# Diffusion backbone on eight cores: conv taps set ahead of the recurrence, one square in four on ScalarE, other Fourier evictions, and another order of loads and norms at the start

## What was changed

- Start of layer 0: SyncE holds quarters 2 and 3 of x back until the fourth ada_w slab has landed. VectorE squares x in place of ScalarE. Only quarters 0 and 1 are squared ahead of the adaLN product and normed right behind it; TensorE then runs their y groups and x_r groups, with the square sums of quarters 2 and 3 between them. The second y slab and the first x_r slab get places of their own, so that GpSimd asks for them with no wait.
- Convolution: the diagonal matrices of heads 1 to 3 get places of their own and are written in the first stage of the layer; only the edge copies stay in the recurrence, without the two memsets.
- Recurrence: in step 3 of heads 0 to 2, a squared is computed by ScalarE, as head 3 already has it in all steps.
- Fourier: the evictions of the first two "b" stages and the first "c" stage are all on ScalarE; the later ones stay shared.

```diff
--- before.py
+++ after.py
@@ -236,8 +237,8 @@
 
         if name in ("y0", "y1"):
             return self.Xb[:, (name == "y1") * 4096:(name == "y1") * 4096 + n]
-        if name == "yl0":
-            return self.wb(B_A, n)
+        if name in ("yl0", "yl1", "xl0"):
+            return self.wb({"yl0": B_A, "yl1": B_OM, "xl0": B_OM + 8192}[name], n)
         if name in ("xr0", "xr1"):
             o = 8192 + (name == "xr1") * 4096
...
@@ -262,6 +263,12 @@
 
         return self.wb(B_RAW + cc * 4160, 8 * SEGP).rearrange("p (s t) -> p s t", s=8)
 
+    def tap(self, hd, cc, k):
+        if hd == 0:
+            return self.diag[:, cc, k, :]
+        o = 1024 + (((hd - 1) * 2 + cc) * 4 + k) * 128
+        return self.Xb[:, o:o + 128]
+
     def conv(self, hd, cc, lo, hi):
         return self.wb((B_CONV1 if hd % 2 else B_CONV0) + cc * 4096 + lo * 2, hi - lo)
...
@@ -326,7 +333,11 @@
 
 
 def y_slot(l, i):
-    return "yl0" if l == 0 and i == 0 else "y%d" % i
+    return ("y%d" if l else "yl%d") % i
+
+
+def xr_slot(l, hd):
+    return "xl0" if l == 0 and hd == 0 else "xr%d" % (hd % 2)
 
 
...
+    def opening(self):
+
+        p = self.p
+        for q in range(2):
+            self.eight_squares(q)
+        g = self.hold(("mod", -1), 5, p.s_dve, 1 + 4 * L)
         for gi in range(4):
             self.landed(("ada", gi), "ring%d" % gi)
             w = p.slot("ring%d" % gi)
@@ -460,17 +491,25 @@
                     c0 = k * QW + (j - gi * 4) * 128
                     ins = self.mm(g.b, w[:, c0:c0 + 128], p.csb[:, k:k + 1], k == 0, k == 7, j, j + 1)
             ins.then_inc(p.s_ada0, 1)
-        for q in range(NQ):
+        for c in range(8):
+            if c % 4 == 0:
+                self.landed(("y", 0, c // 4), y_slot(0, c // 4))
+            for q in range(2):
+                self.y_group(0, c, q, LOW)
+        self.landed(("xr", 0, 0), xr_slot(0, 0))
+        for cc in range(2):
+            self.eight_squares(2 + cc)
+            for q in range(2):
+                self.xr_group(0, 0, cc, q, LOW)
+        for q in (2, 3):
             for c in range(8):
-                self.square(0, q, c)
-        for l in range(L):
-            self.first(l)
-            self.recurrence(l)
-            self.fourier(l)
-            self.merge(l)
-            self.out_proj(l)
-            self.ffn(l)
-        self.squares(0)
+                self.y_group(0, c, q, LOW)
+            for cc in range(2):
+                self.xr_group(0, 0, cc, q, LOW)
+
+    def eight_squares(self, q):
+        for c in range(8):
+            self.square(0, q, c)
 
...
@@ -510,10 +549,11 @@
 
     def conv_group(self, l, hd, cc, q, among):
         p = self.p
-        self.pe.wait_ge(p.s_pad, (l * 8 + hd * 2 + cc) * 8 + 8)
+        self.pe.wait_ge(p.s_taps, (l * 8 + hd * 2 + cc) * 4 + 4)
+        self.pe.wait_ge(p.s_pad, pads_at(l, hd * 2 + cc))
         g = self.bank(("conv", l, hd, cc, q), among)
         for k in range(4):
-            ins = self.mm(g.b, p.diag[:, cc, k, :], p.raw(cc)[:, 2 * q:2 * q + 2, k:k + SEGW], k == 0, k == 3)
+            ins = self.mm(g.b, p.tap(hd, cc, k), p.raw(cc)[:, 2 * q:2 * q + 2, k:k + SEGW], k == 0, k == 3)
...
@@ -772,13 +813,30 @@
             sp = p.der[:, l * ND + D_KKH:l * ND + D_KKH + 16]
             self.act.wait_ge(p.s_lam, l + 1)
             act.activation(out=sp, in_=sp, func=AF.Ln, bias=p.onet[:]).then_inc(p.s_lam, 1)
-        for q in range(NQ):
-            self.act.wait_ge(p.s_x[q], 16)
+        self.std(0, 0)
+        self.std(0, 1)
+        for q in range(2):
             for c in range(8):
-                self.square(c, q)
-            if q:
-                self.norm(0, q - 1)
-        self.norm(0, 3)
+                self.modulate(0, q, c)
+        for c in range(8):
+            for q in range(2):
+                self.gelu(0, c, q)
+        self.std(0, 2)
+        for c in range(8):
+            self.modulate(0, 2, c)
+        for cc in range(2):
+            for q in range(2):
+                self.xr(0, 0, cc, q)
+        self.std(0, 3)
+        for c in range(8):
+            self.modulate(0, 3, c)
+            self.gelu(0, c, 2)
+        self.xr(0, 0, 0, 2)
+        self.xr(0, 0, 1, 2)
+        for c in range(8):
+            self.gelu(0, c, 3)
+        self.xr(0, 0, 0, 3)
+        self.xr(0, 0, 1, 3)
         for l in range(L):
             self.first(l)
...
@@ -884,7 +937,7 @@
                 self.freed(("gr", l, hd, st, 1))
                 act.activation(out=p.a(s), in_=p.a(s), func=AF.Exp, bias=p.derv(l, D_KKH + pidx),
                                scale=p.derv(l, D_KKH + pidx)).then_inc(p.s_exp, 1)
-                if hd == 3:
+                if hd == 3 or st == 3:
                     if s > 1:
                         self.act.wait_ge(p.s_a2, s)
...
                 self.freed(("xf", l, 15))
-                for b in range(0, 8, 2):
+                for b in range(0, 8, 1 if fc < 2 else 2):
                     g = self.full(("fb", l, fc, b))
                     act.activation(out=p.u_block(fc, b), in_=p.ps.t[:, g.b, :].rearrange("p (g t) -> p g t", g=32),
                                    func=AF.Identity).then_inc(g.free, 1)
             elif stage == "c":
-                for i in range(0, 8, 2):
+                for i in range(0, 8, 2 if fc else 1):
                     g = self.full(("fc", l, fc, i))
...
         g = p.ps.at[("mod", -1)]
         self.step(v.tensor_tensor(out=p.mod[0][:, 0:16], in0=p.ps.t[:, g.b, 0:16], in1=p.plt[:, P_ADAB:P_ADAB + 16], op=ALU.add))
         self.stepped()
         v.scalar_tensor_tensor(out=p.sc[0][:, 0:8], in0=p.mod[0][:, 8:16], scalar=1.0, in1=p.plt[:, P_N1G:P_N1G + 8],
                                op0=ALU.add, op1=ALU.mult).then_inc(p.s_mod, 1)
-        for q in range(NQ):
-            self.dve.wait_ge(p.s_x[q], 16)
+        for q in range(2):
+            for c in range(8):
+                self.normed(0, q, c)
+        for q in (2, 3):
+            self.squares(q)
+        for q in (2, 3):
             self.norm(0, q)
         for l in range(L):
...
+    def squares(self, q):
+
+        p = self.p
+        self.dve.wait_ge(p.s_x[q], 16)
+        for c in range(8):
+            i = q * 8 + c
+            if i > 1:
+                self.dve.wait_ge(p.s_ssq, i - 1)
+            self.nc.vector.tensor_tensor(out=p.scrb[i % 2][:], in0=p.xv(c, q), in1=p.xv(c, q), op=ALU.mult).then_inc(p.s_sq, 1)
+
...
+    def taps(self, l, hd, cc):
+
+        p = self.p
+        c = hd * 2 + cc
+        for k in range(4):
+            self.nc.vector.tensor_scalar(out=p.tap(hd, cc, k), in0=p.identf[:], scalar1=p.plv(l, P_CONVW + k * 8 + c), scalar2=None,
+                                         op0=ALU.mult).then_inc(p.s_taps, 1)
+
     def pads(self, l, hd, cc):
 
 
         p = self.p
         v = self.nc.vector
-        c = hd * 2 + cc
-        self.dve.wait_ge(p.s_const, 7)
-        if c > 1 or l:
-            pl, pc = (l, c - 2) if c > 1 else (l - 1, c + 6)
-            self.full(("conv", pl, pc // 2, pc % 2, 3))
-        for k in range(4):
-            v.tensor_scalar(out=p.diag[:, cc, k, :], in0=p.identf[:], scalar1=p.plv(l, P_CONVW + k * 8 + c), scalar2=None,
-                            op0=ALU.mult).then_inc(p.s_pad, 1)
         raw = p.raw(cc)
         keep = p.misct[:, M_KEEP:M_KEEP + 1]
-        v.memset(raw[:, 0, 0:2], 0.0).then_inc(p.s_pad, 1)
-        v.memset(raw[:, 7, 258:259], 0.0).then_inc(p.s_pad, 1)
+        if hd == 0:
+            v.memset(raw[:, 0, 0:2], 0.0).then_inc(p.s_pad, 1)
+            v.memset(raw[:, 7, 258:259], 0.0).then_inc(p.s_pad, 1)
+        else:
+            self.full(("conv", l, hd - 1, cc, 3))
         for q in range(NQ):
             self.freed(("xr", l, hd, cc, q))
...
-        self.pads(l, 0, 0)
-        self.pads(l, 0, 1)
+        self.dve.wait_ge(p.s_const, 7)
+        for cc in range(2):
+            if l:
+                self.full(("conv", l - 1, 0, cc, 3))
+            self.taps(l, 0, cc)
+            if l:
+                self.freed(("wo", l - 1, 7, 3))
+            self.pads(l, 0, cc)
+        self.full(("y", l, 3, 3))
+        for hd in range(1, 4):
+            for cc in range(2):
+                self.taps(l, hd, cc)
         for cc in range(2):
             for q in range(NQ):
...
@@ -1106,7 +1190,7 @@
                     self.finish_step(l, hd * 4 + st - 1)
                 if hd == 3 and st:
                     self.xf(l, st * 4 - 1)
-                if hd < 3:
+                if hd < 3 and st < 3:
                     self.dve.wait_ge(p.s_exp, s + 1)
...
                 self.freed(("xf", l, 15))
-                for b in range(1, 8, 2):
+                for b in range(1, 8 if fc > 1 else 1, 2):
                     g = self.full(("fb", l, fc, b))
                     v.tensor_copy(out=p.u_block(fc, b), in_=p.ps.t[:, g.b, :].rearrange("p (g t) -> p g t", g=32)).then_inc(g.free, 1)
             elif stage == "c":
-                for i in range(1, 8, 2):
```

(62 more changed lines are left out.)

## The computation

```python
def block(x, mod, ...):
    shift1, scale1, gate1, shift2, scale2, gate2 = mod          # mod = c_silu @ ada_w + ada_b
    h = rmsnorm(x, norm1_g) * (1.0 + scale1) + shift1
    z = h @ w_in + b_in                                         # 1024 -> 4608
    x_r, y_r = z[..., :D_RNN], z[..., D_RNN:2 * D_RNN]
    x_f = z[..., 2 * D_RNN:2 * D_RNN + D_FNET]
    g = jax.nn.sigmoid(z[..., 2 * D_RNN + D_FNET:])
    x_r = depthwise_conv(x_r, conv_w, conv_b)                   # width 4
    # per head and direction: r, i = sigmoid(x wa + ba), sigmoid(x wx + bx); a = exp(-8 r softplus(-lam))
    # h_t = a_t h_(t-1) + sqrt(1 - a_t^2) (i_t x_t), forward and backward, summed
    rec = rglru_bidir(x_r, ...)
    out_a = (rec * jax.nn.gelu(y_r)) @ w_lru_out
    out_b = fourier_mix(x_f, on_grid) @ w_fnet_out              # real DFT over positions and 64 channels
    mixed = (g[..., :D_MODEL] * out_a + g[..., D_MODEL:] * out_b) @ w_out
    x = x + gate1 * mixed
    h2 = rmsnorm(x, norm2_g) * (1.0 + scale2) + shift2
    uv = h2 @ ffn_w_in
    return x + gate2 * ((jax.nn.silu(uv[..., :D_FF]) * uv[..., D_FF:]) @ ffn_w_out)
```

## The kernel as it stood

| | |
|---|---|
| median of 3 runs | 4549.49 us (4548.7 to 4606.16) |
| the profiled execution | 4550.51 us, span of its slowest core (7) 4549.5 us |
| spans of the eight cores | 4534.7 to 4549.5 us |
| granted TensorE clock, mean per core | 0.960 to 0.964 |
| PE busy | 4094.6 us (90%) |
| DVE busy | 2062.9 us (45%) |
| ACT busy | 1825.1 us (40%) |
| the chain that ended last | PE 82%, ACT 6%, issue 5%, DVE 3%, DMA 3% |

### Profiler output for the unedited kernel

One profiled execution on the slowest core, in us unless ns is written; L12 is line 12 of the kernel. 1 busy time (PEld: TensorE's weight loads), 2 busy tenths in 40 slices (PEclk: granted clock), 3 DMA queues, 4 the chain that ended last, 5 costly groups with the idle time before them and its releaser, 6 DMA issues.

```text
span 4549.5 us, 55630 instructions; the slowest of 8 cores (4534.7 to 4549.5 us)
## 1 busy us (share of the span) xinstructions
PE 4094.6 (90%) x20256; PEld 1875.6 (41%) x20256; DVE 2062.9 (45%) x2321; ACT 1825.1 (40%) x2236; POOL 496.7 (11%) x579
## 2 busy tenths in 40 slices
PE   2866899999997799999998779999999678999997
PEld 0333444444443354444443344444444234444443
DVE  2377634313139953522225983431312995352222
ACT  3577423313158832422237952331214983242111
POOL 1022110010102110000011211000010001100000
PEclk9977999999998899999999899999999889999999
DMA  7397645356636453447465654534654105344554
GB/s 145 38 89 75 100 48 83 52 77 113 80 74 72 48 100 38 84 64 126 58 105 63 61 91 49 84 52 65 119 68 85 14 0 98 40 69 68 89 95 84
DMA packets 567991, 337.14 MB, mean 74 GB/s; under 512 B 305712, under 2 KB 551472, under 8 KB 564656
## 3 DMA queue, kind: packets, MB, share of 16 engines
q0 software_dynamic: 549760, 255.89, 45.6%
q1 hardware_dynamic: 17968, 77.70, 4.9%
HBM read 555.58 MB, written 33.82 MB: 130 GB/s over the span
## 4 chain that ended last, share of the span: by engine, by line
PE 82%; ACT 6%; issue 5%; DVE 3%; DMA 3%; another core or an unknown queue 0%; DVEq 0%; ACTq 0%; POOL 0%; POOLq 0%
PE ps_all L436 82%; DMA scr<-ada_w 2%; ACT W L909 1%; ACT L909 1%; ACT W L896 1%; DMA RG<-ada_w 1%; DVE ps_all L1042 1%; ACT X L909 1%; DVE X L1154 1%; ACT scrb L807 0%; ACT L896 0%; ACT H L823 0%; ACT W L847 0%; ACT W L885 0%; DVE scr L1057 0%
## 5 line engine op out<-in xcount | busy, mean ns | idle before, releaser
L436 PE MATMUL ps_all<-H,RG 128*128 128x512 bf16 x4608 | 1018.1, 379 | 0.0
L436 PE MATMUL ps_all<-H,X 128*128 128x512 bf16 x3968 | 919.2, 387 | 6.6 <-ACT RG L834 4.0
L436 PEld LDWEIGHTS ps_all<-H,RG 128*128 128x128 bf16 x4608 | 450.8, 98 | 543.7
L1247 DVE TENSOR_TENSOR W<-scr,ps_all 128x512 bf16<-128x512 f32 x352 | 241.7, 687 | 822.7 <-PE ps_all L436 816.9
L436 PEld LDWEIGHTS ps_all<-H,X 128*128 128x128 bf16 x3968 | 395.1, 100 | 497.5 <-issue 48.1
L436 PE MATMUL ps_all<-W,X 128*128 128x512 bf16 x1536 | 430.3, 415 | 145.4 <-ACT W L909 144.9
L807 ACT ACTIVATE scrb<-X 128x512 bf16<-128x512 f32 x288 | 178.4, 626 | 766.4 <-DVE X L1035 717.9
L436 PE MATMUL ps_all<-W,RG 128*128 128x512 bf16 x2112 | 474.1, 379 | 0.0
L1035 DVE SCALAR_TENSOR_TENSOR X<-ps_all,mod,X 128x512 f32<-128x512 f32 x256 | 191.0, 748 | 623.5 <-PE ps_all L436 623.5
L955 ACT ACTIVATE scr<-ps_all 128x512 f32<-128x512 f32 x352 | 207.0, 590 | 624.9 <-PE ps_all L436 619.9
L936 ACT ACTIVATE scr<-ps_all,plt 128x512 f32<-128x512 f32 x256 | 175.5, 687 | 581.9 <-PE ps_all L436 581.9
(11 more groups left out here) (94 smaller groups left out, 3812.4 us busy)
## 6 DMA issues: line engine op xcount, KB each, us to landing
RG<-ffn_w_in POOLq DMA_DIRECT2D x64, 1024.0 KB, 14.0
scr<-ada_w POOLq DMA_DIRECT2D x176, 256.0 KB, 6.3
RG<-ffn_w_out POOLq DMA_DIRECT2D x48, 704.0 KB, 8.5
xs<-X SPq DMA_DIRECT2D x12, 2048.0 KB, 9.0
X<-xs SPq DMA_DIRECT2D x12, 2048.0 KB, 11.1
X<-xT SPq DMA_DIRECT2D x8, 2048.0 KB, 20.1
X<-w_in POOLq DMA_DIRECT2D x64, 256.0 KB, 6.8
W<-ffn_w_in POOLq DMA_DIRECT2D x16, 1024.0 KB, 11.5
```

Source lines behind the costliest of these rows:

```text
L436: return self.nc.tensor.matmul(self.p.ps.t[:, b, c0:c1], lhsT=lhsT, rhs=rhs, start=start, stop=stop)
L1247: self.nc.vector.tensor_tensor(out=p.acts(j, qq), in0=p.scr[2 + qq][:], in1=p.ps.t[:, g.b, :], op=ALU.mult).then_inc(g.free, 1)
```

## Forecast, written ahead of the run

TensorE is the longest engine but waits at layer 0's start, in the recurrence and at the Fourier stage's head. 4549 - 47 (start) - 12 (Fourier) + 4 (recurrence) = 4494 us, range 4468 to 4522.

## Measured

New time over old: 0.9832, so faster.

The changed kernel takes 4471.3, 4471.7 and 4475.1 us where the kernel before takes 4548.7 and 4549.5 us: a ratio of 0.9832, 95% interval 0.9804 to 0.9861. It is faster by about 76 us or 1.7%, and the whole interval lies on the faster side. (Some executions, up to 5254 us, had the cores of one die or both at a lower granted clock; they are left out throughout.)

What follows compares the result with a forecast made beforehand.

Steps and rivals of the forecast that it cites:

- 47 us for the start: Start of layer 0: the convolution's evictions begin at about 148 us in place of 195.6 us, 47 us earlier.
- 12 us for the Fourier stage: Head of the Fourier stage: of TensorE's 42.4 us in four waits, about 3 us of each come back, 12 us.
- 4 us lost in the recurrence: Recurrence, layers 1 to 3: the square on ScalarE costs 1.3 us in each of nine steps, less VectorE's gain; 4 us lost.
- ScalarE would set the pace of the Fourier stage: Fourier stage: ScalarE alone paces 24 evictions, so only about 3 us of each TensorE wait come back.
- moving the taps brings nothing: Recurrence: the taps leave VectorE, which is not what ends last there; no gain was counted for them.
- 57 + 69 + 12 + 8: Start, in us: first y group near 57, forty groups 69, square sums of quarters 2 and 3 12, norm wait 8.
- The feared way to a slower kernel: Recurrence: busier ScalarE lowers TensorE's clock, 2 us per step (128 us), start gives 20: about 4650 us; slower by over 2% 0.02.

## Afterwards

### Why the total was right and its parts were not

The kernel got 76 us faster, 4549 to 4473 us. The main causes are two. The Fourier evictions on ScalarE are worth 44 us: with that part alone the kernel took 4503 to 4505 us. The new start is worth about 41 us: with it alone the kernel took 4505 and 4510 us. The rest, taps and square together, costs some 9 us of that sum.

The prediction said 4494 us, 55 us faster, made of 47 us for the start, 12 us for the Fourier stage and 4 us lost in the recurrence. The sign was right, and so were the waits that it named at the start and before the Fourier evictions. Two sizes were far off in opposite directions, 32 us too little for the Fourier stage and 13 us too much for the start (by the first scan), and two of its reasons did not hold: that ScalarE would set the pace of the Fourier stage, and that moving the taps brings nothing. The total was 21 us too slow and inside its range of 4468 to 4522 us, which is luck in part: with the Fourier term at its measured 44 us and the others as they were, the sum would have been 4462 us and outside.

- **Fourier: the size was wrong, 12 us against 44.** The prediction saw that TensorE waits 42.4 us for evictions queued on VectorE behind the last scan. Then it took three quarters of that back, holding that ScalarE alone would pace 24 evictions. That was the step that failed. It gave no price for an eviction. Alone, one takes 0.60 us in the kernel before, and even at that price ScalarE would fall behind TensorE's 0.44 us a group by only about 4 us in 24 evictions (an estimate from these two times), not by the 7.6 us that were taken off each wait. In a run, 16 of them took 7.95 us, 0.50 us each, against TensorE's 7.07 us for the 16 groups, and the seven banks that these groups use can take up the difference. TensorE's wait fell to 5.8 us, 36.6 us less in all. In layer 1 the stage became 10.2 us shorter where its wait lost 10.4 us. In layer 3 it became 12.8 us shorter for a wait that lost 10.4 us, because the wait had also cost clock, which the prediction did not count: right behind it TensorE's granted clock was 0.60 and 16 matmuls took 6.03 us in place of 3.62, and with the evictions on ScalarE it stayed at 1.00. The Trainium skill, "ScalarE: Activation LUTs", section "What ACT_TABLE_LOAD costs", states that an instruction on a [128, N] tile with immediate scale and bias, as these evictions are, takes 186 ns + 0.833 ns times N and that back-to-back ones overlap by about 93 ns. For 512 columns that makes 613 ns alone and 520 ns in a run, an estimate from that page, and the trace agrees within 5%, with 597 and 497 ns.

- **Start: right mechanism, 30 us against 47.** The prediction had the convolution's evictions begin at 148 us in place of 195.6; they began at 165.4 us, and the first scan came 34 us earlier. Its own terms, 57 + 69 + 12 + 8, add up to 146 us and not 148. Three of them were short. The fourth ada_w slab was put at 45 us and landed by 51.7 us, and TensorE's first y group began at 60.7 us, 4 us later than forecast. The forty y and x_r groups were put at TensorE's full pace, 69 us, and took some 79 us: the granted clock was only 0.67 to 0.76 in the stretches between and behind the square sums. The square sums themselves (10 us against 12) and the waits for the norms (3.5 + 5.5 us against 8) were sized about right. Last, the taps of heads 1 to 3 were taken to be free in the first stage. In layer 0 they are not: the last x_r group is the stage's last TensorE work before the convolution, so VectorE writes 24 taps for 5.84 us while the convolution's banks wait, and with the taps back in the recurrence the first scan came 4.1 us earlier. The hold-back of half of x is 12 us of the gain: without it the fourth slab landed at 63 us and the first scan came 11.8 us later.

- **Recurrence: about even, -2 us against +4.** The reasoning that ScalarE ends last there was borne out. With the square back on VectorE the kernel took 4457 and 4458 us, some 15 us less, and the recurrences were 11 us shorter, 8 us of that in layers 1 to 3 where the prediction had its cost; the rest lies in layer 0, where the cores of one execution differ by more than that. With the square on ScalarE both other engines wait for it (1.75 and 1.98 us in one step 3 of layer 1), and TensorE's waits for the convolution's evictions on ScalarE are 12.5 us in all against 1.6 us without. What the prediction missed is the taps: it said that VectorE is not what ends last, so that moving them brings nothing. With the new start, the recurrences took 937.8 us with the taps in them and 929.7 us with the taps moved out and the Fourier evictions changed as well, 8 us less; how much of it is the taps' alone is open, since the Fourier change by itself had made them 3 us shorter. The two effects hide each other in the total. By layer the square costs 3.8, 2.6, -0.2 and 5.2 us. In the layer of -0.2 us TensorE waits 2.9 us less with the square back, but its granted clock is 0.89 against 0.91 and its matmuls take 3.1 us more; why the clock differs is not shown.

- **The feared way to a slower kernel did not come.** ScalarE's longer step 3 did not drag TensorE's granted clock down. In the recurrences of layers 1 to 3 it is 0.90 to 0.91 after and 0.88 to 0.90 before (median of the cores). Over the whole kernel, in the profiled executions, its mean is 0.965 to 0.969 per core after and 0.960 to 0.964 before; most of that rise is the Fourier evictions', as with them alone it is 0.965 to 0.968.

### What to carry to other kernels

Where an engine's evictions stand in program order behind a long serial tail (here a last scan and 5 us of products), TensorE stops once its banks are full. Most of that wait can be had by giving the first evictions to the engine that is free, provided that it keeps close to TensorE's pace: price it by what a run of the same instruction takes, not by a lone one. Count also what the wait costs behind it in clock, here up to 2.4 us for a wait of 12.4 us. Small work moved "ahead" must be looked at in the layer where the stage ahead has no slack: in layer 0 it stood right before what TensorE waited for. And a change made of several parts should be measured by parts: one part here, the square, took back some 15 us of what the others gave.

### What the runs showed of the hardware

- Loads that convert fp32 to bf16 (those of the weights, on GpSimd's queue q0) wrote half as many bytes for the same share of the DMA engines as plain fp32 loads (those of x, on SyncE's queue q1). In the kernel before, core 3, from 20 to 60 us, with both in flight (packets, MB written, share of the 16 engines):

```profile
q0 software_dynamic: 3174, 3.20, 55.0%
q1 hardware_dynamic: 3173, 6.40, 53.3%
```

  In the changed kernel from 40 to 51 us, with quarters 0 and 1 of x landed and only converting loads left, they took the whole of the engines and wrote at 152 GB/s, against 240 GB/s for both kinds together. The windows of the two (core 3, columns as above):

```profile
20.00:60.00 40.00, 2.98 (x96) 2.81 (x96) 0.00 (x0) 1.15 (x2) 0.00 (x0) 1.00 1.08 240
```
```profile
40.00:51.00 11.00, 7.22 (x104) 3.60 (x104) 10.29 (x9) 0.66 (x1) 0.00 (x0) 1.00 1.11 152
```

  Taking away 4 MB of plain load ahead of the slabs brought the last of them only 10 us earlier. That the bytes read, and not those written, set the time is argued from these rates; no run had the slabs without the conversion.
- ScalarE's eviction of a 128x512 bank took 0.60 us with gaps between and 0.50 us in a run (7.95 us for 16).
- A stop of TensorE can cost time behind it as well: after 12.39 us of waiting the granted clock was 0.60 over the next 6.1 us, and 16 matmuls took 6.03 us where 16 like them took 3.62 us at a clock of 1.00.
